# Down projection of a decoder layer: six of eight output blocks with the tokens stationary and the weights split in two parts

### What does this kernel compute?

```python
def run_trunk(x, ...):
    h = rmsnorm(x, g_mix[l]);  proj = h @ w_in[l]          # HGRN2 heads and pooling heads
    ...
    x = x + jnp.concatenate([y_a, y_b], axis=-1).astype(x.dtype) @ w_out[l]
    x = x + cross_attend(rmsnorm(x, g_cross[l]), mem_k[l], mem_v[l], w_cq[l], w_co[l])
    a, bgate = jnp.split(rmsnorm(x, g_ffn[l]) @ w_ffn_in[l], 2, axis=-1)
    x = x + (jax.nn.silu(a) * bgate) @ w_ffn_out[l]        # the down projection: 2816 -> 1024
    return rmsnorm(x, g_final), ...
```

### What does the change do?

The first 768 of the 1024 output columns of the down projection are computed with the tokens stationary: for each of the 22 blocks k of s, the block's high and low parts (128 features x 128 tokens) are the stationary operands and 768 columns of split weights move past them, in pieces of 512 and 256 columns, three matmuls each. ScalarE makes the high parts and VectorE the low parts, of 17 weight units and of s. The result has the tokens on the partitions; the residual is transposed to meet it, and its part of the output is scaled by token. The sample token's share of these columns is made on VectorE, as multiply-adds of the unsplit weights into one accumulator (128 x 768), which TensorE transposes and VectorE reduces. The last two blocks (256 columns) stay as they were. Six of the 17 units are loaded into buffers of their own during the feed-forward, between its own units; the others go through the ring. Nine units are split and added for the sample inside the feed-forward loop, at steps 9 to 14 and 19 to 21. The sample's attention output is summed with transposes and a reduction on VectorE instead of matmuls with one column. Some buffers lie elsewhere, and some semaphores are shared. The core of the diff:

```diff
+DOWN = FIRST["down"]
+TM = 768
+TB = TM // P
+TU = 17
+EXTRA = 6
+THIGH = 12
+def down_pieces(k):
+    g, r = divmod(k, 4)
+    a, b = (((3 * g, 0), (3 * g, W)), ((3 * g + 1, 0), (3 * g, TM)), ((3 * g + 1, W), (3 * g + 2, 0)), ((3 * g + 2, 256), (3 * g + 2, TM)))[r]
+    pieces = ((0, a, W), (1, b, TM - W))
+    return pieces[::-1] if r == 1 else pieces
+UNIT_PIECES = tuple(tuple((k, half, at, width) for k in range(FB) for half, (u, at), width in down_pieces(k) if u == j) for j in range(TU))
+def ring(u):
+    return u if u < DOWN else u - EXTRA
+def unit_at(r):
+    return r if r < DOWN else r + EXTRA
...
             def load_upto(u):
                 while loaded[0] <= min(u, UNITS - 1):
                     n = loaded[0]
+                    if DOWN <= n < DOWN + EXTRA:
+                        loaded[0] += 1
+                        continue
                     if n >= NSLOT:
-                        sp.wait_ge(used, n - NSLOT + 1)
-                    sp.dma_start(*unit(n, slice(MIDDLE if n < 2 else 0, KB))).then_inc(raw_in[n % NSLOT], 16)
+                        sp.wait_ge(used, unit_at(ring(n) - NSLOT) + 1)
+                    sp.dma_start(*unit(n, slice(MIDDLE if n < 2 else 0, KB))).then_inc(raw_in[ring(n) % NSLOT], 16)
...
+            load_upto(FIRST["ffn"] + 7)
+            sp.wait_ge(stored, 6 * 16)
+            sp.wait_ge(xr_made, 2 * len(GROUPS))
+            for n in range(EXTRA):
+                sp.dma_start(extra[n][:, :, :], t["weights"][DOWN + n].rearrange("p (k c) -> p k c", k=KB)).then_inc(extra_in[n // 3], 16)
+                load_upto(FIRST["ffn"] + 9 + 2 * n)
+            sp.dma_start(grow[:, :], t["g_rows"]).then_inc(small_in, 16)
             load_upto(UNITS - 1)
-            for n, (a, b) in enumerate(Y_PARTS[0:1]):
-                sp.wait_ge(y_made, n + 1)
-                sp.dma_start(t["y"][:, a:b, :], y_out_tile[:, a:b, :]).then_inc(stored, 16)
-            sp.wait_ge(stored, (6 + len(Y_PARTS)) * 16)
+            sp.wait_ge(y_made, 2)
+            sp.dma_start(t["y"][:, W:YW], y_all[:, W:YW]).then_inc(stored, 16)
+            sp.wait_ge(stored, 8 * 16)
...
+            def down_hi(j):
+                act.wait_ge(*use_of(DOWN + j))
+                if j == 0:
+                    act.wait_ge(stored, 6 * 16)
+                if j >= THIGH:
+                    act.wait_ge(used, DOWN + j - THIGH + 1)
+                width = D if j < TU - 1 else W
+                act.activation(flat_unit(down_high(j))[:, 0:width], flat_unit(down_raw(j))[:, 0:width], ACT.Copy).then_inc(hi_made, 1)
+            def row_hi(f):
+                act.wait_ge(s_made, f + 1)
+                act.activation(s_hi[:, f, :], s[:, f, 0:OWN], ACT.Copy).then_inc(s_hi_made, 1)
             for f in range(FB):
                 act.wait_ge(ab_made, f + 1)
                 act.activation(ab[f % 4][:, 0, :], ab[f % 4][:, 0, :], ACT.Silu).then_inc(silu_made, 1)
+                if f:
+                    row_hi(f - 1)
+                if f in DOWN_AT:
+                    down_hi(DOWN_AT.index(f))
+            row_hi(FB - 1)
             act.preload_act_table_set(LN_EXP)
...
+            for j in range(len(DOWN_AT), TU):
+                down_hi(j)
+                if j == len(DOWN_AT) + 2:
+                    for n, (a, b) in enumerate(((0, W), (W, TM))):
+                        act.wait_ge(turned, n + 1)
+                        act.activation(x3t[:, a:b], bank[n][:, 0:b - a], ACT.Copy).then_inc(turned_made, 1)
+            for n, (a, b) in enumerate(((W, TM), (0, W))):
+                act.wait_ge(x4t_made, n + 1)
+                act.activation(x3t[:, a:b], x4t[:, a:b], ACT.Square, accum_out=row_ss[:, n:n + 1]).then_inc(row_ss_made, 1)
...
+            step(act.activation(rb4[:, :], bank[4][:, 0:NC], ACT.Ln, scale=1.0 / D, bias=eps[:, 0:1]))
+            act.activation(rb4[:, :], rb4[:, :], ACT.Exp, scale=-0.5).then_inc(rb4_made, 1)
+            act.wait_ge(ss4_done, 2)
+            step(act.activation(row_root[:, :], bank[5][:, 0:1], ACT.Ln, scale=1.0 / D, bias=row_bias[:, 0:1]))
+            act.activation(row_root[:, :], row_root[:, :], ACT.Exp, scale=-0.5).then_inc(rb4_made, 1)
+            act.wait_ge(rb4_made, 2)
+            act.wait_ge(x4t_made, 3)
+            step(act.activation(y_all[:, 0:W], x4t[:, 0:W], ACT.Copy, scale=row_root[:, 0:1]))
+            act.dma_start(t["y"][:, 0:W], y_all[:, 0:W]).then_inc(stored, 16)
...
+            dve.wait_ge(spv_done, 1)
+            dve.tensor_reduce(ao[:, :, OWN:NC].rearrange("p k c -> p (k c)"), pm[:, 6:8, :].rearrange("p b (k m) -> p (b k) m", k=4), AX_X,
+                              ALU.add).then_inc(spv_made, 1)
...
+            def row_lo(f):
+                dve.wait_ge(s_hi_made, f + 1)
+                dve.tensor_tensor(s_lo[:, f, :], s[:, f, 0:OWN], s_hi[:, f, :].bitcast(F32), ALU.subtract).then_inc(s_lo_made, 1)
+            added = [PARTS]
+            def down_part(j):
+                dve.wait_ge(*use_of(DOWN + j))
+                for k, half, at, width in UNIT_PIECES[j]:
+                    dve.wait_ge(s_made, k + 1)
+                    w = flat_unit(down_raw(j))[:, at:at + width]
+                    out = sacc[:, half * W:half * W + width]
+                    if k == 0:
+                        dve.tensor_scalar(out, w, s[:, k, OWN:NC], None, ALU.mult).then_inc(part_added, 1)
+                    else:
+                        dve.wait_ge(part_added, added[0])
+                        dve.scalar_tensor_tensor(out, w, s[:, k, OWN:NC], out, ALU.mult, ALU.add).then_inc(part_added, 1)
+                    added[0] += 1
+                dve.wait_ge(part_added, added[0])
+                dve.wait_ge(hi_made, len(SPLIT) + j + 1)
+                width = D if j < TU - 1 else W
+                dve.tensor_tensor(flat_unit(down_low(j))[:, 0:width], flat_unit(down_raw(j))[:, 0:width],
+                                  flat_unit(down_high(j))[:, 0:width].bitcast(F32), ALU.subtract).then_inc(lo_made, 1)
...
+                if f > 1:
+                    row_lo(f - 2)
+                if f in DOWN_AT:
+                    down_part(DOWN_AT.index(f))
             row(FB - 1)
-            for d in range(KB):
-                dve.wait_ge(used, DOWN_UNIT[d] + 1)
-                dve.tensor_tensor(xres[:, d, :], bank[DOWN_BANK[d]][:, 0:NC], xres[:, d, :], ALU.add).then_inc(x4_made, 1)
-                if 0 < d < KB - 1:
-                    dve.wait_ge(x4_sq, d + 1)
-                    if d > 1:
-                        dve.wait_ge(x4_sum, d - 1)
-                    dve.tensor_tensor(ysum[:, :], ysum[:, :], ysq[:, d % 2, :], ALU.add).then_inc(x4_sum, 1)
+            row_lo(FB - 2)
+            row_lo(FB - 1)
+            for j in range(len(DOWN_AT), TU):
+                down_part(j)
+            dve.wait_ge(turned_made, 2)
+            for m, (n, a, b) in enumerate(((1, W, TM), (0, 0, W))):
+                dve.wait_ge(down_done, m + 1)
+                dve.tensor_tensor(x4t[:, a:b], bank[6 + n][:, 0:b - a], x3t[:, a:b], ALU.add).then_inc(x4t_made, 1)
+            dve.wait_ge(down_done, 3)
...
+            dve.wait_ge(turned, 3)
+            step(dve.tensor_reduce(sdown[:, :], pm[:, 0:2, :].rearrange("p b (k m) -> p (b k) m", k=4)[:, 0:TB, :], AX_X, ALU.add))
+            dve.tensor_tensor(xres[:, 0:TB, OWN:NC], xres[:, 0:TB, OWN:NC], sdown[:, :].unsqueeze(2), ALU.add).then_inc(x4_made, 1)
...
+            dve.wait_ge(down_done, 4)
+            dve.tensor_tensor(xres[:, KB - 1, :], bank[3][:, 0:NC], xres[:, KB - 1, :], ALU.add).then_inc(x4_made, 1)
             dve.wait_ge(rb4_made, 1)
-            for a, b in Y_PARTS:
-                dve.wait_ge(x4g_made, b)
-                dve.tensor_tensor(y_out_tile[:, a:b, :], xg[:, a:b, :], rb4[:, :].unsqueeze(1).to_broadcast([P, b - a, NC]),
-                                  ALU.mult).then_inc(y_made, 1)
+            dve.wait_ge(x4g_made, 3)
+            dve.tensor_tensor(y_all[:, TM:TM + 2 * NC].rearrange("p (k c) -> p k c", k=2), xg[:, TB:KB, :],
+                              rb4[:, :].unsqueeze(1).to_broadcast([P, 2, NC]), ALU.mult)
+            dve.tensor_scalar(y_all[:, TM + 2 * NC:YW].unsqueeze(2), xg[:, 0:TB, OWN:NC], rb4[:, OWN:NC], None, ALU.mult).then_inc(y_made, 1)
+            dve.wait_ge(rb4_made, 2)
+            dve.wait_ge(x4t_made, 3)
+            dve.tensor_scalar(y_all[:, W:TM], x4t[:, W:TM], row_root[:, 0:1], None, ALU.mult).then_inc(y_made, 1)
...
-                        last = pe.matmul(bank[7][:, k:k + 1], vc[:, 0, k * P:(k + 1) * P], ones[:, 0:1], start=True, stop=True)
+                        last = pe.transpose(bank[6 + k // 4][:, k % 4 * P:(k % 4 + 1) * P], vc[:, 0, k * P:(k + 1) * P], ident[:, :])
...
-            for d in range(KB):
-                pe.wait_ge(ab_made, FB - KB + 1 + d)
+            def down_matmuls(k):
+                for half, (j, at), width in down_pieces(k):
+                    pe.wait_ge(lo_made, len(SPLIT) + j + 1)
```

(166 more changed lines are left out.)

15 lines of the change are left out of this document (2 added, 13 removed).

### What did one profiled run look like?

The page is one execution under the profiler, slowest core; times in us unless marked ns, Lnnn a source line. Parts: engine busy times, 40 slices in busy tenths (PEclk is TensorE's granted clock), DMA queues, the critical chain, the costliest instruction groups (busy, mean ns, idle before and its releaser), DMA issues.

```text
span 369.0 us, 6118 instructions; the slowest of 8 cores (364.1 to 369.0 us)
## 1 busy us (share of the span) xinstructions
PE 358.5 (97%) x2658; PEld 340.6 (92%) x2658; DVE 141.8 (38%) x228; ACT 103.5 (28%) x174; POOL 34.2 (9%) x54
## 2 busy tenths in 40 slices
PE   4999999999999999999999999999999999999994
PEld 4899999888889999999998889999999999999993
DVE  0771169985003479731464662141212121111102
ACT  2656784074102397010052241003101010020001
POOL 0001031061000008000300000120000000000000
PEclk9699999999999999999999999999999999999998
DMA  6999983600006699938999543899998888899701
GB/s 129 281 334 330 311 289 65 223 0 2 0 0 227 194 329 142 284 118 281 319 294 323 183 198 123 274 306 320 323 330 300 304 273 304 289 307 296 247 2 57
DMA packets 24390, 82.20 MB, mean 223 GB/s; under 512 B 4249, under 2 KB 5017, under 8 KB 23339
## 3 DMA queue, kind: packets, MB, share of 16 engines
q1 hardware_dynamic: 23931, 81.29, 68.8%
q10 hardware_dynamic: 432, 0.53, 0.6%
HBM read 78.59 MB, written 3.21 MB: 222 GB/s over the span
## 4 chain that ended last, share of the span: by engine, by line
PE 96%; DMA 2%; ACT 0%; DVE 0%; issue 0%; DVEq 0%; ACTq 0%
PE pm L973 39%; PE pm L984 11%; PE pm L1296 11%; PE pm L1076 4%; PE pm L1074 4%; PE pm L1075 4%; PE pm L1133 2%; PE pm L1134 2%; PE pm L1135 2%; PE pm L1213 2%; DMA raw<-in_weights 2%; PE pm L1214 2%; PE pm L1215 2%; PE pm L994 2%; PE pm L1101 2%; PE pm L1258 1%
## 5 line engine op out<-in xcount | busy, mean ns | idle before, releaser
L973 PE MATMUL pm<-xg,raw 128*128 128x129 f32 x832 | 93.6, 274 | 0.0
L973 PEld LDWEIGHTS pm<-xg,raw 128*128 128x128 f32 x832 | 93.2, 191 | 0.0
L1296 PE MATMUL pm<-s,raw 128*128 128x129 f32 x352 | 39.5, 274 | 0.0
L1296 PEld LDWEIGHTS pm<-s,raw 128*128 128x128 f32 x352 | 39.4, 191 | 0.0
L415 ACT ACTIVATE w_hi<-raw 128x1024 fp32r<-128x1024 f32 (+1 forms) x24 | 23.6, 1015 | 47.6 <-DMA raw<-in_weights 31.4
L984 PE MATMUL pm<-xp_hi,w_hi 128*128 128x448 f32 x128 | 32.6, 387 | 3.5 <-ACT xp_hi L445 3.5
L935 DVE TENSOR_TENSOR ab<-pm,rb 128x258 f32<-128x258 f32 x22 | 9.3, 427 | 62.1 <-PE pm L973 56.9
L984 PEld LDWEIGHTS pm<-xp_hi,w_hi 128*128 128x128 f32 x128 | 25.2, 200 | 6.0 <-ACT xp_hi L445 3.7
L637 DVE TENSOR_TENSOR w_lo<-raw,w_hi 128x1024 fp32r<-128x1024 f32 x20 | 25.3, 1278 | 5.7 <-ACT w_hi L415 5.5
L611 ACT ACTIVATE ab<-ab 128x129 f32<-128x129 f32 x22 | 6.8, 311 | 63.5 <-DVE ab L935 63.5
L973 PE MATMUL pm<-xog,raw 128*128 128x129 f32 (+1 forms) x192 | 23.2, 278 | 0.0
(11 more groups left out here) (233 smaller groups left out, 516.7 us busy)
## 6 DMA issues: line engine op xcount, KB each, us to landing
raw<-in_weights SPq DMA_DIRECT2D x124, 512.0 KB, 5.8
xp<-in_x_before SPq DMA_DIRECT2D x7, 448.0 KB, 11.0
xt<-in_x_rows SPq DMA_DIRECT2D x3, 1024.0 KB, 20.9
xt<-in_x_rows SPq DMA_DIRECT2D x2, 512.0 KB, 21.7
mem<-in_mem SPq DMA_DIRECT2D x1, 1024.0 KB, 5.5
kc<-in_cache_k SPq DMA_DIRECT2D x1, 1024.0 KB, 6.9
vc<-in_cache_v SPq DMA_DIRECT2D x1, 1024.0 KB, 9.6
out_mem_k<-kT SPq DMA_DIRECT2D x1, 1024.0 KB, 11.2
```

The source lines that it names most:

```text
L973: last = pe.matmul(out, raw[u % NSLOT][:, k, :], x[:, k, cols], start=k == 0, stop=k == KB - 1)
L1296: last = pe.matmul(bank[DOWN_BANK[d]][:, 0:NC], raw[u % NSLOT][:, k, :], s[:, j, :], start=j == 0, stop=j == FB - 1)
```

### What were the times without the change?

| | |
|---|---|
| time, median of 3 runs | 369.12 us (369.0 to 369.72) |
| the profiled execution: its own time, span of its slowest core | 370.81 us, 369.0 us |
| spans of the eight cores | 364.1 to 369.0 us |
| TensorE busy | 358.5 us, 97% |
| VectorE, ScalarE, GpSimd busy | 141.8, 103.5, 34.2 us |
| read from HBM, written | 78.59 MB, 3.21 MB |
| chain that ended last | TensorE 96%, DMA 2%; the down projection's line (L1296) 11% |

### What was predicted before the run?

TensorE, never waiting from the feed-forward to the last projection matmul, was taken to bound the kernel. The terms -29.6 + 22.5 + 1.3 + 0.5 + 0.8 + 0.7 = -3.8 us gave 365.3 us, range 362.4 to 368.8.

### Faster or slower?

New time over old: 1.0131, so slower.

The kernel takes 374.3 us (373.98 to 374.73) against 369.06 us before on the same chip: a ratio of 1.0131, 95% interval 1.0097 to 1.0164. It is 1.3% slower; 365.3 us was forecast.

The account below looks back on a forecast made before the run.

Parts of the forecast that it names:

- The matmuls: Down projection: 29.6 us of matmuls go, 22.5 us of split-weight matmuls and 1.3 us of transposes come in.
- The tail: End of the kernel: a second pair of Ln and Exp and a copy before the store add about 0.5 us.
- the step that failed: Down projection: VectorE's eight left units, some 21 us beginning about 1.5 us late, nearly fit beside TensorE's matmuls and transposes.
- The term of 0.8 us: Down projection: the last unit from VectorE comes a little late, costing 0.8 us.
- The loads: Feed-forward: six early units crowd the queue, which catches up about when the ring runs out; TensorE waits 0.7 us.
- The strongest way to the other side: Feed-forward: the ring runs dry, TensorE waits 3 us and may lose 2 us more to the clock, giving 370.5 us.
- its clock term: After the feed-forward wait, TensorE comes back at a lower granted clock and loses 2 us more.
- Adding the two waits: In the sum, VectorE's lateness of 0.8 us and TensorE's 0.7 us of waiting for loads are added.

Follow-up runs that it names:

- the hold later: Changed kernel, with the load queue issuing two more feed-forward units before waiting for the residual and first early unit: 373.29 us, 1.0142 of the kernel before.

### Why was the prediction wrong?

The forecast was 365.3 us, 3.8 us less than before; the kernel took 374.3 us, 5.2 us more. The main cause: the split stage (the down projection's first 768 columns) ends 0.9 us behind a stretch of 34.15 us in which VectorE makes the sample's multiply-adds and the low parts of eleven units, and this stretch begins only when the first down-projection unit that comes through the ring has landed, at 316.6 to 321.0 us, because the queue of loads was full from 250 to 328 us. TensorE, for whose matmuls the change was made, waits behind both. With the sample's multiply-adds taken off VectorE the kernel took 367.75 us (0.9955 of the kernel before), with five of the six early loads left out 368.19 us (0.9973), with both 363.75 us (0.9826), against a ratio of 1.0131 for the change as it is. Either cause alone is worth some 6 us, and together they are the whole way from a loss of 1.3% to a gain of 1.7%.

Point by point:

- **The matmuls: right, but for 0.8 us.** The forecast took 29.6 us of float32 matmuls out and put 22.5 us of split ones and 1.3 us of transposes in. Where nothing made TensorE wait, the split stage with its six transposes lasted 23.85 us and the last two blocks with the other six 10.65 us, together 34.5 us instead of 39.5: a gain of 5.0 us where the terms gave 5.8. Each of the 22 rows cost about 1.06 us instead of 1.02, as the 256-column matmuls follow each other every 0.12 us.
- **The tail: smaller than feared.** Put at 0.5 us more, it grew by 0.1 us (6.0 to 6.1 us by medians); the second Ln and Exp act on one column (0.24 and 0.20 us).
- **VectorE: the step that failed.** The forecast let VectorE finish nine of the seventeen units inside the feed-forward, start the other eight 1.5 us behind it, take 21 us for them (2.8 us a unit, the last one half as wide), and be 0.8 us late. Two things were mis-sized. The eight units took 22.8 us: a 512-column multiply-add takes 0.75 us and one of 256 columns 0.48, and with the gaps between them three pieces are 1.93 us and two are 1.60, where 1.5 was put, beside 1.22 us for the low part; a unit of three pieces is 3.1 us. And the ninth unit stands in the loop behind the last feed-forward step, so it cannot be inside: even with no load late, VectorE came to the tenth 5.2 us after TensorE had begun the split stage (325.77 against 320.56 us on one core, 5.2 us on all). So the start came 3.7 us later than it was put and the units took 1.8 us more: 5.2 + 22.8 = 28.0 us, and the stage ends 0.9 us behind that, where its matmuls and transposes alone take 23.85 us. The term of 0.8 us was 5.1 us with no load late (28.9 against 23.85 us), and 7.2 us with the late loads (31.0 us).
- **The loads: right in kind, wrong in size and in reach.** The forecast put 0.7 us of waiting in the feed-forward, since the ring would run out about when the queue caught up. The feed-forward grew by 2.1 to 4.9 us, 4.1 us by the median, and with one early unit loaded in place of six it did not grow at all. The strongest way to the other side that the forecast named was this one, with 3 us of it and 370.5 us; its clock term was not needed, the granted clock was 1.00 there. What it missed is that the queue does not catch up. The six early units and the gains table are 3.5 MB; at 324 GB/s that is 10.9 us of queue time, and a unit of the feed-forward, for which TensorE takes 1.79 us and the queue 1.62 us, leaves only 0.17 us to spare. By this estimate the 36 units behind the early ones win back only 6 us. The delay was still there at the end of the feed-forward, where VectorE waited 1.4 to 3.2 us for its next unit.
- **Adding the two waits: near the mark as totals, wrong as a picture.** VectorE's lateness and the waits for loads were added as independent terms. Taken away one by one, the multiply-adds are worth 1.8% and the early loads 1.6%, and both together 3.1%, so the two costs nearly add. But a wait of TensorE does not stand by itself. With the early units spread thinner, TensorE's waits for loads fell from 1.1 to 3.9 us to at most 1.4 us, and nothing was gained (1.0162 of the kernel before): the time came back as waits for VectorE, which waited 2.5 to 4.4 us for a unit that landed as before. When VectorE was relieved of the multiply-adds, the same thinner spread gave some 0.3%, which the intervals do not part from nothing.
- **A term that the forecast did not have.** The sample's attention output, made with eight transposes and a reduction instead of sixteen instructions with one column, took 0.91 us less of TensorE on every core (5.36 to 4.44 us up to the next projection). The sum put it at nothing. No run took this edit back alone, so that the kernel would be about 0.9 us slower still without it is read from the traces and not shown.

The Trainium skill, VectorE: DVE Perf Modes, section on the TRN2 errata, gives (N + 151) / 0.96 ns for a float32 tensor_tensor addition. The estimate from it for the low parts, which are subtractions, is 1.22 us for 1024 columns and 0.69 us for 512, and this trace agrees (1.22 and 0.69 us). The Trainium skill, HBM Reference, Specifications (TRN2), gives about 358 GB/s per core when both cores of a pair stream; the queue here ran at 323 to 332 GB/s at a share of 0.99 to 1.00, somewhat below it, and never above over such a stretch.

The 0.91 us of the attention output is most of the 1.1 us by which the feed-forward starts earlier (medians 241.3 and 240.2 us). What stays open is the rest, 0.2 us: the starts spread over 5 us on the cores before and 1.7 us after. Also, whether a schedule exists that keeps the whole computation and turns the 5.0 us of TensorE into time was not tried.

### What carries over to other kernels?

When work is moved to a faster form on the busiest engine, lay the helper engine's work beside it on a clock, unit by unit, from the moment its input can exist: eight units that take 22.8 us and begin 5.2 us late do not fit under 23.85 us of matmuls, however idle that engine's average looks (38% before). A unit placed in the loop step of the last input counts as behind the loop. Early loads into a queue that already runs at its limit do not only cost where they stand: the delay lives on until the spare rate (here an estimated 0.17 us a unit) has paid it back, and it is read from the first consumer that finds its unit missing. And before a wait is subtracted from the time, see whether the engine's next wait grows by as much.

### What did the runs show of the hardware?

- A chain of dependent multiply-adds and subtractions on VectorE is as regular as a clock: 34.13 to 34.16 us for eleven units on all cores of four kernels (the change as it is, and with the early loads spread, the hold later, and one early unit), whether it began at 312 or at 321 us. Such a constant, read core by core, shows what paces a stage better than the busy shares do.
- A float32 multiply-add with a scalar from memory (scalar_tensor_tensor) took 748 ns for 512 columns and 483 ns for 256, against 691 ns for the subtraction of 512 columns; by the two widths its fixed part is an estimated 0.22 us, about 0.06 us more than the subtraction's, and splitting a unit into three pieces pays it three times.
- The wait from issue to landing was a median of 13.0 us for a 512 KB unit from 225 to 345 us, against 5.4 us before. The ring of ten units covers 10 x 1.79 = 17.9 us, and the six early units took 16.7 us (median).
